# Adding up a head's four tiles on GpSimd ahead of the mean and variance matmuls

## The chip, the core and the metric

The kernel runs on 1 core of one Trainium2 chip. The metric is device time in microseconds, the median of several executions of the same program; three runs of the kernel before stand below.

## The reference

A decoder of two trunk layers is run on 256 prompt tokens and 8 x 8 new tokens (320 columns in all). In each layer one large projection feeds a retention branch of 4 heads and a causal convolution branch; their gated sum and a SwiGLU network follow. The change concerns the layer norm over the 512 values of each retention head:

```python
    o, r_new = retention_chunkwise(q, k, v, r0)
    o = layer_norm(o, ret_gn_gain.reshape(N_RET_HEADS, RET_DV))
...
    mu = jnp.mean(xf, axis=-1, keepdims=True)
    xc = xf - mu
    y = xc * lax.rsqrt(jnp.mean(xc * xc, axis=-1, keepdims=True) + EPS) * g
```

With 4 heads and 2 layers there are 8 such norms, each with one mean and one mean of squares.

## The kernel before

Tensors lie with features on the 128 partitions and the 320 tokens along the row. The weights come as units of 8 blocks of 128 x 128 in a ring of four buffers, fetched on SyncE's queue. ScalarE and VectorE split each unit into a high and a low part (`whi`, `wlo`), three units ahead of TensorE, and TensorE computes hi x hi, hi x lo and lo x hi for each block: 24 matmuls of 320 columns for a unit (`unit`, lines 405 to 422).

A head has 12 such units (queries, keys, values, gate). The rest of the retention work of a head, called late work, is threaded between the matmuls of the 12 units of the next head (for the last head of a layer, between the 8 units of the gate that follows). The function `late(l, hd, j, k)` on TensorE does it: at unit j, behind block k, it issues what the tables of positions name. `BACK_AT` (5, 7) transposes the new tokens' output back, `MEAN_AT` (6, 5) takes the mean, `VAR_AT` (7, 7) the mean of squares. All late results go through three PSUM banks `aux` in rotation, in a fixed order of 31 writes for each head.

The norm goes through four engines in turn. ScalarE copies the head's output into `oT`, 4 tiles of 128 x 320 (lines 808 and 821). TensorE multiplies the 4 tiles with `ones_v`, a matrix of 1/512, into one bank, which leaves the mean on all partitions (line 596). VectorE subtracts it from `oT` (`centre`, line 1116). ScalarE squares `oT` into `sqo`, also 4 tiles (line 826). TensorE multiplies these with `ones_v` (line 605). ScalarE turns the variance into `rstd` (lines 780 and 787), and VectorE normalises (line 1130). The matmuls of `ones_v` are in plain float32 and are recorded as two passes each.

GpSimd (POOL) has the states. A head's 16 states of 128 x 512 pass through two buffers of four, `state0` and `state1`, in four turns: once VectorE has updated a buffer (`update`, line 1098), GpSimd stores it, waits until the store has landed, and loads the turn after next into the same buffer (lines 299 and 257). It also stores the prompt's state (`rp_out`, line 311), runs the convolution taps of the new tokens before the first head, and sums convolution results for the convolution's own norm (`conv_pair_sum`, line 337, and `sum_of_squares`). Its queue is in order: an instruction that waits holds all behind it.

VectorE, besides the splits and the state updates, runs the prompt's convolution as taps (line 1067), spread over the units by tables; at units 5 and 6 of a head it does 2 and 3 of them, each of two instructions, before the centring. For the last head of a layer it also splits the gated heads into parts (`glo`, line 1032), which TensorE reads in the next stage.

Of the kernel before, what the change touches and what calls it, by code (L numbers as in the profile page):

```python
# [18 lines left out]
ALU = mybir.AluOpType  # L19
# [9 lines left out]
T = SEQ + DB * DS  # L29
HEADS = 4  # L30
# [19 lines left out]
SQS, SQ_RET, SQ_CONV, SQ_POST, SQ_FFN, SQ_POST2 = 44, 8, 12, 20, 28, 36  # L50
STATS, ST_X, ST_CMEAN, ST_CVAR, ST_POST, ST_FFN, ST_POST2 = 10, 1, 5, 6, 7, 8, 9
RSTDS, RS_RET, RS_CONV, RS_POST, RS_FFN, RS_POST2 = 9, 1, 5, 6, 7, 8
AUX_HEAD, AUX_ACT, AUX_DVE = 31, 9, 22
# [13 lines left out]
A_KT, A_KTS, A_S, A_V, A_VS, A_P, A_U, A_PU, A_U2, A_XT, A_MEAN, A_VAR = 0, 1, 2, 3, 6, 8, 10, 18, 20, 28, 29, 30  # L67
# [6 lines left out]
QUADS, QUAD = 4, 4  # L74
# [13 lines left out]
def program(nc, w, xin, consts, params, r_in, c_in, x_out, rp_out, rs_out, cp_out, cs_out):  # L88
    ctx = ExitStack()
    with ctx:  # L90
        def sem(name):
            return ctx.enter_context(nc.semaphore(name))
# [5 lines left out]
        def sb(name, *shape, dtype=F32, offset=None):  # L98
            where = at[0] if offset is None else offset
            if offset is None:  # L100
                at[0] += -(-4 * math.prod(shape) // 32) * 32
            return nc.alloc_sbuf_tensor_at(name, [P, *shape], dtype, offset=where)
# [17 lines left out]
        ones_v = sb("ones_v", P)  # L120
# [32 lines left out]
        pst = sb("pst", 2, DV)  # L153
# [4 lines left out]
        oT = sb("oT", 4, T)  # L158
# [5 lines left out]
        sqo = sb("sqo", 4, T)  # L164
# [17 lines left out]
        aux = bank[4:7]  # L182
# [6 lines left out]
        aux_done = sem("aux_done")  # L189
# [3 lines left out]
        sq_done = sem("sq_done")  # L193
        stat_read = sem("stat_read")
        rstd_done = sem("rstd_done")
        act_aux = sem("act_aux")
# [3 lines left out]
        pad_zeroed = sem("pad_zeroed")  # L200
        h_value, h_hi, h_ready = sem("h_value"), sem("h_hi"), sem("h_ready")
        dup_ready, k_signed, v_signed = sem("dup_ready"), sem("k_signed"), sem("v_signed")
        conv_sum = sem("conv_sum")
        g_hi, g_ready = sem("g_hi"), sem("g_ready")
        z_hi, z_ready = sem("z_hi"), sem("z_ready")
        m_hi, m_ready = sem("m_hi"), sem("m_ready")
# [19 lines left out]
        r_stored = [sem(f"r_stored{i}") for i in range(2)]  # L226
        pst_stored = sem("pst_stored")
# [27 lines left out]
        def _(pool):  # L255
            def load(l, j):
                pool.dma_start(state[j % 2][:, :, :], r_in[l * (HEADS * QUADS) + j]).then_inc(r_loaded[j % 2], 16)
# [35 lines left out]

            def head(l, hd, last):
                H = l * HEADS + hd
                def store(q):

                    pool.wait_ge(dve_aux, H * AUX_DVE + (5 + QUAD * (q + 1)))
                    pool.dma_start(rs_out[H * QUADS + q], state[q % 2][:, :, :]).then_inc(r_stored[q % 2], 16)  # L299

                def load_after(q):

                    pool.wait_ge(r_stored[q % 2], H * 32 + 16 * (q // 2 + 1))
                    load(l, hd * QUADS + q + 2)

                for q in range(2):
                    store(q)
                    load_after(q)

                pool.wait_ge(act_aux, H * AUX_ACT + 7)  # L310
                pool.dma_start(rp_out[H], pst[:, :, :]).then_inc(pst_stored, 16)
                store(2)
                store(3)
                if not last:
                    load_after(2)
                    load_after(3)

            def sum_of_squares(l):

                pool.tensor_tensor(sqz[:, 0:4, :], sqz[:, 0:4, :], sqz[:, 4:8, :], ALU.add).then_inc(conv_sum, 1)  # L320
                pool.wait_ge(conv_sum, l * 7 + 5)
                pool.tensor_tensor(sqz[:, 0:2, :], sqz[:, 0:2, :], sqz[:, 2:4, :], ALU.add).then_inc(conv_sum, 1)
                pool.wait_ge(conv_sum, l * 7 + 6)
                pool.tensor_tensor(sqz[:, 0, :], sqz[:, 0, :], sqz[:, 1, :], ALU.add).then_inc(conv_sum, 1)
# [23 lines left out]
            for l in range(DEPTH):  # L348
# [14 lines left out]
                for hd in range(HEADS - 1):  # L363
                    head(l, hd, False)
                conv_pair_sum(l, 1)
                head(l, HEADS - 1, True)
                conv_pair_sum(l, 2)
                conv_pair_sum(l, 3)
# [33 lines left out]
        def _(pe):  # L402
# [55 lines left out]
            def aux_free(H, pos, first=False):  # L458

                if pos >= 3:  # L460
                    who, n = READER[pos - 3]
                elif first:
                    return
                else:
                    who, n = READER[BEFORE[pos]]
                    H = H - 1
                if who == "act":
                    pe.wait_ge(act_aux, H * AUX_ACT + (n + 1))
                else:
                    pe.wait_ge(dve_aux, H * AUX_DVE + (n + 1))  # L470
# [119 lines left out]
            def late_mean(l, hd):  # L590
                H = l * HEADS + hd
                aux_free(H, A_MEAN)

                pe.wait_ge(act_aux, H * AUX_ACT + 8)
                for e in range(4):
                    mm = pe.matmul(aux[A_MEAN % 3][:, 0:T], ones_v[:, :], oT[:, e, :], start=(e == 0), stop=(e == 3))
                mm.then_inc(aux_done, 1)

            def late_var(l, hd):
                H = l * HEADS + hd  # L600
                aux_free(H, A_VAR)

                pe.wait_ge(sq_done, l * SQS + (hd + (SQ_RET + 1)))
                for e in range(4):
                    mm = pe.matmul(aux[A_VAR % 3][:, 0:T], ones_v[:, :], sqo[:, e, :], start=(e == 0), stop=(e == 3))
                mm.then_inc(aux_done, 1)

            def late(l, hd, j, k):

                at = (j, k)  # L610
                if at in ((0, 2), (0, 5)):
                    late_out(l, hd, (2, 5).index(k))
                if at == (0, 4):
                    late_within(l, hd)
                if at in QUERY_AT:
                    late_query(l, hd, QUERY_AT.index(at))
                if at in UPDATE_AT:
                    late_update(l, hd, UPDATE_AT.index(at) // 2, UPDATE_AT.index(at) % 2)
                if at in PROMPT_STATE_AT:
                    late_prompt_state(l, hd, PROMPT_STATE_AT.index(at))  # L620
                if at == BACK_AT:
                    late_back(l, hd)
                if at == MEAN_AT:
                    late_mean(l, hd)
                if at == VAR_AT:
                    late_var(l, hd)
# [27 lines left out]
            with pe.Fori(0, DEPTH) as l:  # L654
# [89 lines left out]
                for n in range(KT):  # L744
# [4 lines left out]
                    for p in range(3):  # L749
                        u = U_DOWN + 3 * n + p  # L750
                        unit(l, u // RING, u % RING, n % 4, tile_of(fhi, flo), k0=8 * p, n=min(8, FT - 8 * p),
                             start=(p == 0), stop=(p == 2),
# [712 lines left out]
```

## Time and profile before

| what | value |
|---|---|
| median of 3 runs | 1626.48 us (1625.97 to 1627.17) |
| the profiled execution | 1627.17 us, its span 1625.4 us |
| TensorE busy | 1559.7 us, 96% of the span |
| VectorE busy | 1133.8 us, 70% |
| ScalarE busy | 666.1 us, 41% |
| GpSimd busy | 285.8 us, 18% |
| mean granted TensorE clock | 0.989 of full speed |

The span runs from the first to the last instruction. Busy time counts work and not waits. The heads take about 72 us each, from 134 to 423 us in the first layer and from 930 to 1225 us in the second. In the timelines a row shows start and duration in us, the engine, the line, the operation, the tile written and the tiles read, the number of merged instructions, and in brackets the engine's idle time just before and what ended it.

### The profile page before, as it was taken

How to read it: one execution, taken by the hardware profiler on the slowest of the kernel's cores; microseconds unless marked ns; L12 is line 12 of the kernel's file. 1: busy time of each engine (PE TensorE's matmuls, PEld its weight loads, DVE VectorE, ACT ScalarE, POOL GpSimd, SP SyncE). 2: the span in 40 equal slices, each digit the busy share in tenths (PEclk: the TensorE clock that was granted, in tenths of full speed). 3: DMA queues.
4: the chain of work that ended last, by engine and by line, in shares of the span. 5: the costliest groups of instructions: out<-in, count | busy, mean ns of one | idle time of the engine just before them, and what ended most of it. 6: DMA issues, size and time to landing. Idle time of an engine off the chain costs nothing.

```text
span 1625.4 us, 28225 instructions
## 1 busy us (share of the span) xinstructions
PE 1559.7 (96%) x10008; PEld 1433.0 (88%) x10008; DVE 1133.8 (70%) x1684; ACT 666.1 (41%) x973; POOL 285.8 (18%) x257
## 2 busy tenths in 40 slices
PE   6988999999999999999989999999999999999997
PEld 5987878786899999999979979687779998999997
DVE  6999887887767577654456988779786675555544
ACT  4323434353455353433343335253445544444433
POOL 6971100001110019910000400001020100000000
PEclk8999999999999999999999999999999999999999
DMA  6444846556344424444435555647364442444443
GB/s 258 143 170 143 292 149 241 194 209 238 124 143 149 171 92 155 153 144 156 156 116 165 199 185 219 220 170 281 136 219 156 149 137 79 160 151 143 154 156 114
DMA packets 64562, 275.69 MB, mean 170 GB/s; under 512 B 7232, under 2 KB 7232, under 8 KB 55232
## 3 DMA queue, kind: packets, MB, share of 16 engines
q1 hardware_dynamic: 52560, 192.17, 34.7%
q0 software_dynamic: 11888, 82.04, 14.0%
q8 instruction: 66, 1.08, 0.3%
q14 instruction: 48, 0.39, 0.1%
HBM read 230.30 MB, written 43.89 MB: 169 GB/s over the span
## 4 chain that ended last, share of the span: by engine, by line
PE 77%; DVE 10%; issue 6%; DMA 4%; ACT 2%; DVEq 0%; POOL 0%; ACTq 0%
PE bank L414 22%; PE bank L416 21%; PE bank L415 21%; DMA rs_out<-state 3%; DVE wlo L1032 2%; DVE acc L1067 2%; PE bank L551 2%; DMA state<-r_in 2%; PE bank L448 1%; PE bank L586 1%; PE bank L568 1%; DVE state L1098 1%; PE bank L534 1%; PE bank L503 1%; DVE x L1336 1%
## 5 line engine op out<-in xcount | busy, mean ns | idle before, releaser
L414 PE MATMUL bank<-hhi,whi 128*128 128x320 f32 x2016 | 656.7, 326 | 11.8 <-DVE wlo L1032 9.2
L1032 DVE TENSOR_TENSOR wlo<-wring,whi 128x1024 fp32r<-128x1024 f32 x363 | 475.0, 1312 | 257.0 <-ACT whi L769 203.0
L416 PE MATMUL bank<-hhi,wlo 128*128 128x320 f32 x2016 | 624.8, 310 | 0.0
L415 PE MATMUL bank<-hlo,whi 128*128 128x320 f32 x2016 | 624.5, 310 | 0.0
L414 PEld LDWEIGHTS bank<-hhi,whi 128*128 128x128 f32 x2016 | 380.1, 189 | 73.1 <-issue 58.3
L415 PEld LDWEIGHTS bank<-hlo,whi 128*128 128x128 f32 x2016 | 380.7, 189 | 6.5 <-issue 3.8
L416 PEld LDWEIGHTS bank<-hhi,wlo 128*128 128x128 f32 x2016 | 380.1, 189 | 0.0
L769 ACT ACTIVATE whi<-wring 128x1024 fp32r<-128x1024 f32 x264 | 277.5, 1055 | 236.9 <-PE bank L416 236.5
L1067 DVE SCALAR_TENSOR_TENSOR acc<-up,par,acc 128x256 f32<-128x256 f32 x480 | 230.0, 544 | 0.0
L795 ACT ACTIVATE whi<-wring 128x1024 fp32r<-128x1024 f32 x96 | 101.4, 1056 | 99.6 <-PE bank L416 99.6
L799 ACT ACTIVATE sig<-bank 128x320 f32<-128x320 f32 x92 | 40.3, 438 | 209.0 <-PE bank L416 195.5
L414 PE MATMUL bank<-fhi,whi 128*128 128x320 f32 x352 | 111.9, 318 | 0.0
L415 PE MATMUL bank<-flo,whi 128*128 128x320 f32 x352 | 108.5, 308 | 0.0
L416 PE MATMUL bank<-fhi,wlo 128*128 128x320 f32 x352 | 108.5, 308 | 0.0
L1098 DVE SCALAR_TENSOR_TENSOR state<-state,con,bank 128x512 f32<-128x512 f32 x128 | 89.0, 744 | 12.8 <-PE bank L568 10.4
L299 POOL DMA_DIRECT2D rs_out<-state x32 | 17.3, 541 | 382.5 <-DVE state L1098 382.0
L391 POOL DMA_DIRECT2D par<-params x2 | 1.2, 578 | 469.9 <-DVE acc L1328 469.9
L414 PE MATMUL bank<-ghi,whi 128*128 128x320 f32 x256 | 79.1, 309 | 2.2 <-DVE glo L1032 2.2
L416 PE MATMUL bank<-ghi,wlo 128*128 128x320 f32 x256 | 78.9, 308 | 0.0
L415 PE MATMUL bank<-glo,whi 128*128 128x320 f32 x256 | 78.9, 308 | 0.0
L1353 DVE TENSOR_TENSOR tmp<-bank,sig 128x320 f32<-128x320 f32 x44 | 21.6, 492 | 70.8 <-ACT sig L799 70.8
L415 PEld LDWEIGHTS bank<-flo,whi 128*128 128x128 f32 x352 | 66.1, 188 | 1.1
(155 smaller groups left out, 2012.2 us busy)
## 6 DMA issues: line engine op xcount, KB each, us to landing
wring<-w SPq DMA_DIRECT2D x364, 512.0 KB, 3.3
state<-r_in POOLq DMA_DIRECT2D x32, 1024.0 KB, 7.0
rs_out<-state POOLq DMA_DIRECT2D x32, 1024.0 KB, 5.4
rp_out<-pst POOLq DMA_DIRECT2D x8, 512.0 KB, 7.6
us<-c_in POOLq DMA_DIRECT2D x2, 1216.0 KB, 5.8
cs_out<-us POOLq DMA_DIRECT2D x2, 1216.0 KB, 8.2
cp_out<-up POOLq DMA_DIRECT2D x2, 1144.0 KB, 4.6
con<-consts POOLq DMA_DIRECT2D x1, 1420.0 KB, 9.7
```

The lines of the kernel that those rows point to most:

```text
L299: pool.dma_start(rs_out[H * QUADS + q], state[q % 2][:, :, :]).then_inc(r_stored[q % 2], 16)
L414: pe.matmul(bank[g][:, 0:T], whi[j][:, k, :], hi, start=start and k == 0, stop=False)
L415: pe.matmul(bank[g][:, 0:T], whi[j][:, k, :], lo, start=False, stop=False)
L416: mm = pe.matmul(bank[g][:, 0:T], wlo[j][:, k, :], hi, start=False, stop=stop and k == n - 1)
L551: mm = pe.matmul(X[32 * i:32 * i + 2 * DS, :], qz[:, q % 2, q // 2 * QUAD + i, :], state[q % 2][:, i, :], start=False, stop=(q == QUADS - ...
L769: act.activation(whi[s][:, :, :], wring[s][:, :, :], ACT.Copy).then_inc(hi_done, 1)
L795: act.activation(whi[s][:, :, :], wring[s][:, :, :], ACT.Copy).then_inc(hi_done, 1)
L799: act.activation(dst, src, ACT.Sigmoid).then_inc(sig_done, 1)
L1032: return dve.tensor_tensor(dst, value, hi.bitcast(F32), ALU.subtract)
L1067: dve.scalar_tensor_tensor(out=out, in0=src, scalar=tap, in1=out, op0=ALU.mult, op1=ALU.add).then_inc(conv_step, 1)
L1098: dve.scalar_tensor_tensor(out=st, in0=st, scalar=con[:, ds(hd + C_CD, 1)], in1=aux[pos % 3][:, :], op0=ALU.mult, op1=ALU.add).then_inc(dv ...
L1353: dve.tensor_tensor(tmp[:, n % 4, :], bank[b][:, 0:T], sig[:, n % 4, :], ALU.mult).then_inc(ffn_step, 1)
```

## The change

TensorE's groups of four matmuls become one matmul each. GpSimd adds the four tiles first, in two steps of 640 and of 320 elements a partition, and writes the sum into the first tile of `sqo`; that is done once with `oT` for the mean, and once with the squares in `sqo` themselves. A semaphore `head_sum` counts the four additions of a head: each second addition waits for the first, and TensorE waits for the second. The additions of the mean stand behind the fourth store of the head, those of the squares at its end. The loads move too: the load behind the third store is now issued, with its wait for that store, ahead of the fourth store instead of behind it.

```diff
-                for q in range(2):
-                    store(q)
-                    load_after(q)
-
-                pool.wait_ge(act_aux, H * AUX_ACT + 7)
-                pool.dma_start(rp_out[H], pst[:, :, :]).then_inc(pst_stored, 16)
-                store(2)
-                store(3)
-                if not last:
-                    load_after(2)
-                    load_after(3)
-
+                for q in range(QUADS):
+                    pool.wait_ge(dve_aux, H * AUX_DVE + (5 + QUAD * (q + 1)))
+                    pool.dma_start(rs_out[H * QUADS + q], state[q % 2][:, :, :]).then_inc(r_stored[q % 2], 16)
+                    if q == QUADS - 1:
+
+                        pool.wait_ge(act_aux, H * AUX_ACT + 8)
+                        pool.tensor_tensor(sqo[:, 0:2, :], oT[:, 0:2, :], oT[:, 2:4, :], ALU.add).then_inc(head_sum, 1)
+                        pool.wait_ge(head_sum, H * 4 + 1)
+                        pool.tensor_tensor(sqo[:, 0, :], sqo[:, 0, :], sqo[:, 1, :], ALU.add).then_inc(head_sum, 1)
+                    if not (last and q >= 2):
+
+                        pool.wait_ge(r_stored[q % 2], H * 32 + 16 * (q // 2 + 1))
+                        load(l, hd * QUADS + q + 2)
+                    if q == 1:
+
+                        pool.wait_ge(act_aux, H * AUX_ACT + 7)
+                        pool.dma_start(rp_out[H], pst[:, :, :]).then_inc(pst_stored, 16)
+
+                pool.wait_ge(sq_done, l * SQS + (hd + (SQ_RET + 1)))
+                pool.tensor_tensor(sqo[:, 0:2, :], sqo[:, 0:2, :], sqo[:, 2:4, :], ALU.add).then_inc(head_sum, 1)
+                pool.wait_ge(head_sum, (l * HEADS + hd) * 4 + 3)
+                pool.tensor_tensor(sqo[:, 0, :], sqo[:, 0, :], sqo[:, 1, :], ALU.add).then_inc(head_sum, 1)
...
-                pe.wait_ge(act_aux, H * AUX_ACT + 8)
-                for e in range(4):
-                    mm = pe.matmul(aux[A_MEAN % 3][:, 0:T], ones_v[:, :], oT[:, e, :], start=(e == 0), stop=(e == 3))
-                mm.then_inc(aux_done, 1)
+                pe.wait_ge(head_sum, H * 4 + 2)
+                pe.matmul(aux[A_MEAN % 3][:, 0:T], ones_v[:, :], sqo[:, 0, :], start=True, stop=True).then_inc(aux_done, 1)
...
-                pe.wait_ge(sq_done, l * SQS + (hd + (SQ_RET + 1)))
-                for e in range(4):
-                    mm = pe.matmul(aux[A_VAR % 3][:, 0:T], ones_v[:, :], sqo[:, e, :], start=(e == 0), stop=(e == 3))
-                mm.then_inc(aux_done, 1)
+                pe.wait_ge(head_sum, H * 4 + 4)
+                pe.matmul(aux[A_VAR % 3][:, 0:T], ones_v[:, :], sqo[:, 0, :], start=True, stop=True).then_inc(aux_done, 1)
```

GpSimd's queue for one head, from the prompt's state store on, before (state_95 and state_96 are the two state buffers):

```order
L311 DMA rp_out<-pst 128x1024 [waits act_aux]
L299 DMA rs_out<-state_95 128x2048 [waits dve_aux]
L299 DMA rs_out<-state_96 128x2048 [waits dve_aux]
L257 DMA state_95<-r_in 128x2048 [waits r_stored0]
L257 DMA state_96<-r_in 128x2048 [waits r_stored1]
L299 DMA rs_out<-state_95 128x2048 [waits dve_aux]
```

The same stretch after the change:

```order
L313 DMA rp_out<-pst 128x1024 [waits act_aux]
L299 DMA rs_out<-state_95 128x2048 [waits dve_aux]
L257 DMA state_95<-r_in 128x2048 [waits r_stored0]
L299 DMA rs_out<-state_96 128x2048 [waits dve_aux]
L303 TENSOR_TENSOR sqo<-oT 128x640 [waits act_aux]
L305 TENSOR_TENSOR sqo<-sqo 128x320 [waits head_sum]
L257 DMA state_96<-r_in 128x2048 [waits r_stored1]
L316 TENSOR_TENSOR sqo<-sqo 128x640 [waits sq_done]
L318 TENSOR_TENSOR sqo<-sqo 128x320 [waits head_sum]
L299 DMA rs_out<-state_95 128x2048 [waits dve_aux]
```

Four additions are new; the load of state_95 stands before the store of state_96, and the load of state_96 stands between the two pairs of additions. The last row of each is the first store of the next head.

TensorE at the second group, between the last matmul of unit 7 and the first of unit 8 (`whi_53` is a buffer of the weight ring), before:

```order
L416 MATMUL bank<-hhi,wlo_60 128x320
L470 REGISTER_ALU
L603 REGISTER_ALU [waits dve_aux]
L605 MATMUL bank<-sqo,ones_v 128x320 [waits sq_done]
L605 MATMUL bank<-sqo,ones_v 128x320 x3
L642 REGISTER_ALU
L409 REGISTER_ALU [waits v_copied]
L414 MATMUL bank<-hhi,whi_53 128x320 [waits lo_done]
```

and after:

```order
L417 MATMUL bank<-hhi,wlo_60 128x320
L471 REGISTER_ALU
L603 MATMUL bank<-sqo,ones_v 128x320 [waits head_sum,dve_aux]
L639 REGISTER_ALU
L410 REGISTER_ALU [waits v_copied]
L415 MATMUL bank<-hhi,whi_53 128x320 [waits lo_done]
```

Three of four matmuls are gone, and the wait on ScalarE's squares (`sq_done`) has become one on GpSimd's sums.

## Rows read from the trace of the kernel before

**Rows 1.** The page: busy us (share of the span) of each engine; the chain's shares.

```profile
PE 1559.7 (96%) x10008; PEld 1433.0 (88%) x10008; DVE 1133.8 (70%) x1684; ACT 666.1 (41%) x973; POOL 285.8 (18%) x257
...
PE 77%; DVE 10%; issue 6%; DMA 4%; ACT 2%; DVEq 0%; POOL 0%; ACTq 0%
```

**Rows 2.** Table by stages (us, busy by engine, clock, DMA), one head.

```profile
134.00:206.00 72.00, 70.11 (x430) 57.53 (x429) 62.04 (x115) 29.00 (x46) 4.84 (x9) 1.00 0.65 228
```

**Rows 3.** Chain of waits in order of time: start us, us, what.

```profile
188.99 2.15 PE bank L596 x8
```

**Rows 4.** Timeline of TensorE: start, duration, line, operation [idle before].

```profile
188.83 2.31 PE L596 MATMUL bank<-oT,ones_v 128*128 128x320 f32 x8
...
195.37 2.31 PE L605 MATMUL bank<-sqo,ones_v 128*128 128x320 f32 x8
```

**Rows 5.** Timeline of ScalarE, same head.

```profile
186.38 0.45 ACT L821 ACTIVATE oT<-bank 128x128 f32<-128x128 f32 x2 [3.02 <-PE bank L578]
...
193.33 1.27 ACT L826 ACTIVATE sqo<-oT 128x1280 f32<-128x1280 f32 x1
```

**Rows 6.** Timeline of GpSimd, same head, and one row of another.

```profile
187.00 0.53 POOL L299 DMA_DIRECT2D rs_out<-state  x1 [5.43 <-DVE state L1098]
...
187.52 0.53 POOL L257 DMA_DIRECT2D state<-r_in  x1
...
192.86 0.54 POOL L257 DMA_DIRECT2D state<-r_in  x1 [4.80 <-DMA rs_out<-state]
...
1057.96 0.53 POOL L257 DMA_DIRECT2D state<-r_in  x1 [1.02 <-DMA rs_out<-state]
```

**Rows 7.** Timeline of VectorE, same head.

```profile
186.62 1.67 DVE L1067 SCALAR_TENSOR_TENSOR acc<-up,par,acc 128x256 f32<-128x256 f32 x4
...
189.34 2.46 DVE L1067 SCALAR_TENSOR_TENSOR acc<-up,par,acc 128x256 f32<-128x256 f32 x6
...
191.72 1.48 DVE L1116 TENSOR_TENSOR oT<-oT,bank 128x1280 f32<-128x1280 f32 x1
...
203.33 1.23 DVE L1032 TENSOR_TENSOR wlo<-wring,whi 128x1024 fp32r<-128x1024 f32 x1 [3.53 <-ACT whi L795]
```

**Rows 8.** Timeline of GpSimd, last head of the first layer.

```profile
404.11 1.59 POOL L337 TENSOR_TENSOR pairs<-pairs,acc 128x640 f32<-128x640 f32 x1
...
415.68 5.56 POOL L337 TENSOR_TENSOR pairs<-pairs,acc 128x640 f32<-128x640 f32 x1 [9.98 <-DVE acc L1067]
...
421.32 1.01 POOL L370 TENSOR_TENSOR pairs<-pairs 128x320 f32<-128x320 f32 x1
```

**Rows 9.** Timeline of VectorE, last head of the first layer.

```profile
403.18 3.21 DVE L1067 SCALAR_TENSOR_TENSOR acc<-up,par,acc 128x256 f32<-128x256 f32 x4
...
410.61 1.48 DVE L1116 TENSOR_TENSOR oT<-oT,bank 128x1280 f32<-128x1280 f32 x1
...
415.52 4.29 DVE L1032 TENSOR_TENSOR glo<-go,ghi 128x1280 fp32r<-128x1280 f32 x3
```

**Rows 10.** Timeline of TensorE, last head of the first layer.

```profile
413.45 2.42 PE L605 MATMUL bank<-sqo,ones_v 128*128 128x320 f32 x8 [1.36 <-ACT sqo L826]
...
425.77 0.41 PE L414 MATMUL bank<-ghi,whi 128*128 128x320 f32 x1 [1.10 <-DVE glo L1032]
```

**Rows 11.** Timeline of TensorE: three waits elsewhere.

```profile
254.45 1.05 PE L551 MATMUL bank<-state,qz 128*16 128x512 f32 x8 [1.78 <-DMA state<-r_in]
...
301.17 0.50 PE L568 MATMUL bank<-vst,kst 32*128 32x512 f32 x2 [1.12 <-DVE state L1098]
...
826.79 6.67 PE L455 MATMUL bank<-sq,ones_d 128*128 128x320 f32 x16 [4.80 <-ACT sq L1025]
```

**Rows 12.** Table by stages, around those waits; PEclk is the granted clock.

```profile
252.00:258.00 6.00, 4.22 (x26) 2.23 (x24) 3.84 (x7) 0.93 (x2) 0.54 (x1) 1.00 0.87 335
...
824.25:831.00 6.75, 4.21 (x8) 2.85 (x9) 0.83 (x1) 0.94 (x3) 0.00 (x0) 0.50 0.19 72
...
301.90:305.30 3.40, 3.40 (x14) 1.06 (x12) 3.40 (x8) 0.00 (x0) 0.54 (x1) 0.51 0.63 247
```

More of the change, by code:

```diff
@@ L202, in program @@
         dup_ready, k_signed, v_signed = sem("dup_ready"), sem("k_signed"), sem("v_signed")
-        conv_sum = sem("conv_sum")
+        head_sum, conv_sum = sem("head_sum"), sem("conv_sum")
         g_hi, g_ready = sem("g_hi"), sem("g_ready")
@@ L295, in head @@
                 H = l * HEADS + hd
-                def store(q):
+                for q in range(QUADS):
                     pool.wait_ge(dve_aux, H * AUX_DVE + (5 + QUAD * (q + 1)))
                     pool.dma_start(rs_out[H * QUADS + q], state[q % 2][:, :, :]).then_inc(r_stored[q % 2], 16)
-                def load_after(q):
-                    pool.wait_ge(r_stored[q % 2], H * 32 + 16 * (q // 2 + 1))
-                    load(l, hd * QUADS + q + 2)
-                for q in range(2):
-                    store(q)
-                    load_after(q)
-                pool.wait_ge(act_aux, H * AUX_ACT + 7)
-                pool.dma_start(rp_out[H], pst[:, :, :]).then_inc(pst_stored, 16)
-                store(2)
-                store(3)
-                if not last:
-                    load_after(2)
-                    load_after(3)
+                    if q == QUADS - 1:
[13 more added lines that the diff above has]
+                pool.tensor_tensor(sqo[:, 0, :], sqo[:, 0, :], sqo[:, 1, :], ALU.add).then_inc(head_sum, 1)
             def sum_of_squares(l):
```

## The prediction, made before the changed kernel ran

> **What bounds the kernel now.** I read the page's busy shares and its chain first: TensorE is busy for 96% of the span and carries 77% of the chain that ended last; GpSimd (POOL) is busy for 18% [rows 1]. The table by stages says the same of one head of the retention part: in 72 us TensorE works 70.11, VectorE 62.04 and GpSimd 4.84 [rows 2]. So work taken from TensorE is worth its full time, unless TensorE then waits, and GpSimd has room. The question is only whether GpSimd's sums are ready when TensorE reaches the two matmul groups. For that I read the chain in order of time and the timelines of the four engines through one head. The eight heads run almost alike: the two matmul groups start 6.54 us apart in six of them, 8.1 us apart in the last head of each layer.
>
> **What is removed.** The mean group and the square group are 4 matmuls each, recorded as 8 passes, and each holds 2.15 us of the chain, 0.269 us a pass (the mean's row stands in [rows 3]; the square group at 195.54 reads the same). One matmul is 2 passes, 0.54 us. Each group gives back 1.61 us, and 16 groups 25.8 us. That is the whole possible gain.
>
> **What is added to the first sum.** In the head at 184 to 205 us, ScalarE finishes the last part of oT at 186.38 + 0.45 = 186.83 [rows 5] and TensorE starts the mean at 188.83 [rows 4]. Two microseconds lie between. GpSimd issues the store of the fourth state at 187.00 and is free at 187.53 [rows 6]. Its new order puts the load of the third buffer ahead of that store; in this head it was issued at 187.52 without idle time, so its store had landed and the move costs nothing. In one head of eight that load sat idle for 1.02 us and went out at 1057.96 [rows 6]; there the sum begins some 2 us later, which the second wait (below) swallows. The first addition has 640 elements. The trace shows one in the very place where the new one stands, behind the fourth store of the last head: 404.11, 1.59 us [rows 8]. The second has 320: 1.01 us at 421.32 [rows 8]. With 0.1 us between dependent additions: 187.55 + 1.6 + 0.1 + 1.0 = 190.2, or 191.5 if VectorE's running operation must end first. TensorE thus waits 1.4 to 2.7 us where it saves 1.61. By itself that is about even.
>
> **What the addition does to VectorE.** This decides. The conv taps are two-input operations on SBUF, 1.67 us for a group of four [rows 7]. The same group took 3.21 us at 403.18, with the 1.59 us addition inside it [rows 9]: VectorE lost the addition's whole time, 1.54. In the other direction the addition at 415.68 took 5.56 us beside VectorE's operations that began at 415.52 [rows 8, 9]. The two engines exclude each other here. So the first sum takes 1.54 + 1.0 = 2.5 us from VectorE just ahead of the centring. VectorE has no slack there: taps, a weight split, taps and the centring at 191.72 follow each other without idle time [rows 7]. Centring moves to 194.2 and ends at 195.7.
>
> The Trainium skill (SBUF — State Buffer, Who interferes with whom) says a GpSimd operation and a two-input VectorE operation on SBUF take turns in full, the one issued first holding the port. The trace agrees (4 taps, 1.67 to 3.21 us).
>
> **The second sum.** ScalarE squares oT in 1.27 us behind the centring [rows 5]: 195.7 to 197.0. Then GpSimd: 197.0 + 1.6 + 0.1 (and up to one tap, 0.4, since VectorE is in its taps again) + 1.0, ready at about 200.05. TensorE started this group at 195.37 [rows 4]. It starts 4.68 later and is 1.61 shorter: **3.1 us later for each head**. The wait at the mean lies inside this, since both groups are on one chain from oT to the variance. The load whose wait stands between the two sums on GpSimd's queue went out at 192.86 [rows 6], so it is through well before 197. Behind the sums are only the next head's stores, which wait for state updates two units into that head. Behind TensorE's wait stand the next units' matmuls, so the delay is paid in full; VectorE's own loss of 5 us per head is covered by its idle 3.53 us ahead of 203.33 [rows 7] and the later start of all that TensorE feeds.
>
> **Last head of a layer.** GpSimd also has the convolution's pair sums here. Centring was at 410.61 [rows 9] and only the 320 addition is new ahead of it, as the pair sum at 404.11 moves back: 411.6, ends 413.1, squares to 414.4, sums to 417.6. TensorE was at 413.45 [rows 10]: 4.2 - 1.6 = 2.6 us. But behind the second sum now come two pair additions and a last one, 1.6 + 1.6 + 1.0 us, beside VectorE's taps, three splits of the gated heads and the normalisation, which TensorE awaits at 425.77 (it waits 1.10 there) [rows 10]. From the end of the weight split VectorE has 2.4 + 4.3 + 3.6 us of its own and 6.8 us of GpSimd's additions; before, the latter were 2.6. With a start 1.0 later and 4.2 more held, TensorE gets its rows 5.2 us later; its own delay of 2.6 and what the clock costs lie inside that. I take **5.2 us**.
>
> **The clock.** TensorE's four idle microseconds can cost more. After 4.80 us of idle the granted clock was 0.50, the lower level of 1.2 GHz, over 824.25 to 831.00, and 16 passes took 6.67 us [rows 11, 12]. After only 1.12 us of idle at 301.17, in a stretch of small matmuls, it was 0.51 until 305.30 [rows 11, 12]. That stretch is 3.4 us; in dense matmuls at half rate such a stretch loses 1.7 us. After 1.78 us of idle at 254.45 it stayed at 1.00 [rows 11, 12], and part of a fall can lie inside the idle time. Bounds: 0 and 3.4 us a head (a fall after each of the two waits); I take 1.2 for an ordinary head, by the nearest row, the wait of 4.80. In the last head it hides behind VectorE's lateness and is already in the 5.2.
>
> **Sum.** 6 x (3.1 + 1.2) + 2 x 5.2 = 25.8 + 10.4 = 36.2 us. The profiled execution took 1627.17 us (span 1625.4), so 1663.4 in its own terms; it was the slowest of the three runs, 0.7 above their median. The forecast on the median 1626.48 is **1663 us**.
>
> Bounds of the unknown prices, per head: the exclusion costs VectorE between nothing and 5 us; each of four additions may wait for one more VectorE operation, 0.6 us on average by half a split of 1.23 us [rows 7], 2.4 in all; the clock 0 to 3.4. The floor, with no exclusion: centring stays at 191.72, squares end at 194.60 [rows 5], sums at 197.35, so 1.98 - 1.61 = +0.4 us; 1.0 in the last heads; +4.4 in all. The ceiling: 6 x (3.1 + 2.4 + 3.4) + 2 x (5.2 + 2.4 + 2.0) = +73 us.
>
> One sentence on a page's price: the Trainium skill (GPSIMD Engine Reference, Performance versus the Vector engine) has 4497 ns for an add of 2048 elements, an estimate by that rate is 1.4 and 0.7 us for our sizes, and the sum would be about 8 us lower (0.5 us for each pair of additions); the rows have 1.59 and 1.01.
>
> **The rivals.**
> 1. *Chain as above, clock never falls.* 6 x 3.1 + 2 x 5.2 = 29 us: 1655. For it: the 1.78 us wait ahead of 254.45, which left the clock at 1.00 [rows 11, 12]; against it: the 4.80 us wait. Chance 0.27.
> 2. *No exclusion that matters*, VectorE's taps absorb it: 1631 (+4.4). Against it: 1.67 to 3.21 us in rows 7 and 9. Chance 0.09.
> 3. *Sums are hidden, the gain arrives*: if GpSimd's additions end before TensorE comes, both waits vanish and 25.8 us go: 1601, faster. The place is the 1.3 us from the end of the fourth store's issue (187.53) to the mean (188.83) and the 0.77 us from the squares (194.60) to TensorE (195.37); it decides if both additions together take less than these. GpSimd's low share speaks for it; 1.59 + 1.01 against 0.77 speaks against it. With the waits partly repaid elsewhere some of it might remain. Chance 0.05.
> 4. *Queues and turns go worse*: each addition waits for VectorE as the one at 415.68 did, the clock falls after each wait, or the load's wait for the store (order changed, transfers shared with other state blocks) reaches past the squares and holds the second sum. The store at 187.00 landed by 192.86; it would have to take 4 us more. 6 x 7 + 2 x 9 = 60 us: 1686. Chance 0.19.
>
> The forecast itself has 0.40. A measurement of this kernel tells a difference of 0.2%, 3 us. Faster than that: 0.05, rival 3 alone. Within it: 0.05, the lower half of rival 2. Slower: the rest, 0.90. The range leaves out rivals 2 and 3 and the upper tail of 4: 1636 to 1692.
>
> **What would show it.** In the new profile the first matmul after oT should wait 1.4 to 2.7 us on GpSimd's 320 addition, the second 3.6 to 4.9 us; VectorE's tap groups ahead of the centring should take 2.5 us more than 1.67 + 2.46; the centring should begin about 7.4 us after ScalarE's oT, not 4.9; the granted clock should dip behind most of the second waits; TensorE should wait some 4 us or more for the gated rows in each layer's last head. The forecast is wrong if VectorE's taps keep their times (then the centring stays and rival 2 comes), if the additions at this place are much shorter than 1.59 and 1.01, or if the load between the sums turns out to be what the second sum waits for.

## The result and the profile after

The changed kernel takes 1676.14 us (median of 4 runs, 1673.67 to 1679.14) against 1626.22 us: a ratio of 1.0307, 95% interval 1.0291 to 1.0323. That is 50 us slower, where the forecast said 37, inside its range of 1636 to 1692. The rest of this section asks where 50 us come from, and why not 37.

The page of the changed kernel, the shares of the chain that ended last, answers to the second row of [rows 1]. Below it are the three TensorE rows of its table of waits that have to do with the sums (engine, line, what it waited for: us in total, times, longest).

```profile
PE 71%; DVE 11%; DMA 7%; issue 7%; POOL 2%; ACT 2%; DVEq 0%; ACTq 0%; POOLq 0%
```

```profile
PE bank L603 <- POOL sqo L318: 43.8, 8, 7.1
PE bank L596 <- POOL sqo L305: 15.4, 8, 3.0
PE bank L569 <- DVE state L1095: 14.4, 14, 1.5
...
PE bank L552 <- DMA state<-r_in: 0.7, 3, 0.4
```

TensorE now waits 59.2 us for GpSimd's sums, in 16 waits, 2.7 us at these places before; 25.8 us of matmuls are gone. That makes 30.7 us. The third row is a wait that was there before (13.7 us then). In the last one a little is repaid: the waits for loaded states were 4.3 us. The surprise is in the first line. The chain's share of DMA went from 4% to 7%, and no step of the forecast's sum has a transfer in it.

The timelines of the first head say which transfer. These are GpSimd's rows of the changed kernel, to be held against [rows 6]:

```profile
186.50 0.53 POOL L257 DMA_DIRECT2D state<-r_in  x1 [4.97 <-DMA rs_out<-state]
187.02 0.53 POOL L299 DMA_DIRECT2D rs_out<-state  x1
187.57 1.58 POOL L303 TENSOR_TENSOR sqo<-oT 128x640 f32<-128x640 f32 x1
189.23 0.93 POOL L305 TENSOR_TENSOR sqo<-sqo 128x320 f32<-128x320 f32 x1
197.76 0.57 POOL L257 DMA_DIRECT2D state<-r_in  x1 [7.60 <-DMA rs_out<-state]
198.35 3.03 POOL L316 TENSOR_TENSOR sqo<-sqo 128x640 f32<-128x640 f32 x1
201.46 0.92 POOL L318 TENSOR_TENSOR sqo<-sqo 128x320 f32<-128x320 f32 x1
```

VectorE and ScalarE, same head ([rows 7] and [rows 5]):

```profile
186.56 3.88 DVE L1064 SCALAR_TENSOR_TENSOR acc<-up,par,acc 128x256 f32<-128x256 f32 x4
...
193.88 1.48 DVE L1113 TENSOR_TENSOR oT<-oT,bank 128x1280 f32<-128x1280 f32 x1
...
198.78 1.21 DVE L1029 TENSOR_TENSOR wlo<-wring,whi 128x1024 fp32r<-128x1024 f32 x1
199.92 3.54 DVE L1064 SCALAR_TENSOR_TENSOR acc<-up,par,acc 128x256 f32<-128x256 f32 x4
```

```profile
195.38 1.27 ACT L823 ACTIVATE sqo<-oT 128x1280 f32<-128x1280 f32 x1 [2.00 <-DVE oT L1113]
```

And TensorE ([rows 4]), with the stretch of low clock behind the second wait in the table by stages (the last columns are granted clock, DMA share and GB/s):

```profile
190.30 0.78 PE L596 MATMUL bank<-sqo,ones_v 128*128 128x320 f32 x2 [1.37 <-POOL sqo L305]
...
202.53 1.41 PE L603 MATMUL bank<-sqo,ones_v 128*128 128x320 f32 x2 [7.05 <-POOL sqo L318]
```

```profile
199.75:206.40 6.65, 3.87 (x12) 3.51 (x13) 3.71 (x5) 2.39 (x7) 2.56 (x2) 0.50 0.73 237
```

Read in order. The fourth store is issued at 187.02, at the same time as before the change, but 0.5 us behind a load of 1 MB; before, that load stood behind the store. The two additions for the mean take 1.58 and 0.93 us, and VectorE's four taps take 3.88 us instead of 1.67. The centring moves from 191.72 to 193.88, the squares end at 196.65. Here GpSimd should begin. It stands in the wait of the last load for the landed store until 197.76: the store took 10.7 us from issue to that point, and 5.9 before (9.9 to 11.0 us in the six heads that have this load). The addition of the squares then takes 3.03 us: VectorE's weight split at 198.78 runs its usual 1.21 us first, and the taps at 199.92 take 3.54 us where GpSimd's additions share their time. TensorE idles 7.05 us, its clock falls to 0.50, the lower level, at 199.75, while it still waits, and of the 6.65 us at that level it works 3.87.

The eight waits at the second sum lie between 2.94 and 7.05 us. In the six ordinary heads the squares' addition starts 1.5 to 2.6 us after ScalarE has ended, 11.8 us in all, each time right behind the load that had waited for the store.

The clock's part can be read at a place further on that no sum touches, the state update in the next head, where both kernels wait the same 1.12 us for VectorE. Before it stood at 228.32, now:

```profile
235.80 0.50 PE L569 MATMUL bank<-vst,kst 32*128 32x512 f32 x2 [1.12 <-DVE state L1095]
```

That is 7.5 us later. The first head's waits less the matmuls saved are 1.37 + 7.05 - 3.22 = 5.2. The other 2.3 us are put down to the clock; half of the 3.87 us worked at 0.50 would be 1.9. If each of the eight heads loses some 2 us so (an estimate from this one head), 30.7 + 17 - 3.6 = 44 of the 47.2 us between the spans are told; 3 stay open.

### The profile page after: what moved, and what is told of

It is laid out like the page before. It is cut to its first block, busy times and chain, and to the rows that moved or that the text cites. A ratio compares the mean times of both kernels' runs of the same rounds, so it can differ in the third digit from the quotient of the medians.

```text
span 1672.6 us, 28065 instructions
## 1 busy us (share of the span) xinstructions
PE 1552.1 (93%) x9912; PEld 1429.0 (85%) x9912; DVE 1165.7 (70%) x1684; ACT 665.8 (40%) x973; POOL 327.8 (20%) x289
## 4 chain that ended last, share of the span: by engine, by line
PE 71%; DVE 11%; DMA 7%; issue 7%; POOL 2%; ACT 2%; DVEq 0%; ACTq 0%; POOLq 0%
PE bank L415 20%; PE bank L417 20%; PE bank L416 19%; DMA rs_out<-state 7%; DVE wlo L1029 2%; DVE acc L1064 2%; DVE state L1095 2%; PE bank L587 1%; PE bank L552 1%; PE bank L449 1%; POOL sqo L316 1%; PE bank L535 1%; PE bank L504 1%; DVE x L1333 1%; PE bank L435 1%
## 5 line engine op out<-in xcount | busy, mean ns | idle before, releaser
L415 PE MATMUL bank<-hhi,whi 128*128 128x320 f32 x2016 | 664.4, 330 | 11.7 <-DVE wlo L1029 9.1
L415 PEld LDWEIGHTS bank<-hhi,whi 128*128 128x128 f32 x2016 | 386.1, 192 | 73.1 <-issue 58.9
L416 PEld LDWEIGHTS bank<-hlo,whi 128*128 128x128 f32 x2016 | 386.2, 192 | 7.5 <-issue 5.4
L417 PEld LDWEIGHTS bank<-hhi,wlo 128*128 128x128 f32 x2016 | 385.3, 191 | 0.0
L1064 DVE SCALAR_TENSOR_TENSOR acc<-up,par,acc 128x256 f32<-128x256 f32 x480 | 260.9, 607 | 0.0
```

The lines of the kernel that those rows point to most:

```text
L415: pe.matmul(bank[g][:, 0:T], whi[j][:, k, :], hi, start=start and k == 0, stop=False)
L416: pe.matmul(bank[g][:, 0:T], whi[j][:, k, :], lo, start=False, stop=False)
L417: mm = pe.matmul(bank[g][:, 0:T], wlo[j][:, k, :], hi, start=False, stop=stop and k == n - 1)
L1064: dve.scalar_tensor_tensor(out=out, in0=src, scalar=tap, in1=out, op0=ALU.mult, op1=ALU.add).then_inc(conv_step, 1)
```

## The experiments

**1. The fourth store first.** GpSimd's rows as in the changed kernel, but with the transfers in the old order. In these shortened listings `store(2)` and `store(3)` are the third and fourth store, `load_after(q)` waits until store q has landed and loads into its buffer, and `add oT` and `add squares` are the two pairs of additions:

```diff
-store(2); load_after(2); store(3); add oT; load_after(3); add squares
+store(2); store(3); add oT; load_after(2); load_after(3); add squares
```

> The changed kernel with only GpSimd's transfer order put back: third store, fourth store, the two additions for the mean, then the loads of both buffers, then the additions of the squares. Theory: in the changed kernel the fourth store is issued 0.5 us behind a 1 MB load and lands 9.9 to 10.7 us after its issue (5.9 us before the change); the wait for it stands between the two pairs of additions and holds the second pair 1.7 to 2.6 us beyond the squares in six heads. With the store ahead of the load it lands in about 6 to 8 us, the wait is over before the squares are ready, and some 2 us come back in each of six heads, plus some of the low-clock time behind: 1660 to 1666 us. Rival, turns with VectorE alone: the additions are late because VectorE's operations hold the port; the transfer order has no part and the time stays within 3 us of 1676.

Measured: 1661.83 us, ratio to the kernel before 1.0232 (1.0200 to 1.0264). GpSimd's timeline, and one row of VectorE's:

```profile
186.95 0.53 POOL L298 DMA_DIRECT2D rs_out<-state  x1 [5.42 <-DVE state L1105]
...
190.04 0.57 POOL L257 DMA_DIRECT2D state<-r_in  x1
191.54 0.54 POOL L257 DMA_DIRECT2D state<-r_in  x1 [0.93 <-DMA rs_out<-state]
196.67 1.54 POOL L313 TENSOR_TENSOR sqo<-sqo 128x640 f32<-128x640 f32 x1 [4.59 <-ACT sqo L833]
198.29 0.92 POOL L315 TENSOR_TENSOR sqo<-sqo 128x320 f32<-128x320 f32 x1
```

```profile
196.34 4.34 DVE L1074 SCALAR_TENSOR_TENSOR acc<-up,par,acc 128x256 f32<-128x256 f32 x6
```

The store has landed by 191.54, 4.6 us after its issue. GpSimd is free 4.59 us before the squares, and TensorE waits 3.94 us in this head, 3.1 less than in the changed kernel. Half of that is the hold itself (the addition starts 0.1 us behind the squares, not 1.7). The other half follows from it: the addition now comes in among short taps, which give way to it, and takes 1.54 us; the late one met the weight split and took 3.03. Fourteen microseconds are back, as the transfer theory said.

**2. The sums first.** The order of the change, but the last load behind the squares' additions:

```diff
-store(3); add oT; load_after(3); add squares
+store(3); add oT; add squares; load_after(3)
```

> The changed kernel with one row moved: the additions of the squares stand ahead of the last load and its wait for the fourth store; the load of the third buffer stays ahead of the fourth store as in the change. Theory (the wait for the landed store holds the second pair of additions): the same gain as with the transfer order put back, 1660 to 1666 us, although the store still lands late, 10 us after its issue. If the late store hurts in another way (the next head's loads, the weights), it stays above 1668. Rival, turns with VectorE alone: within 3 us of 1676.

Measured: 1660.81 us (4 runs, 1657.76 to 1672.42), 1.0236 (1.0186 to 1.0287).

**3. Both.**

```diff
-store(2); load_after(2); store(3); add oT; load_after(3); add squares
+store(2); store(3); add oT; load_after(2); add squares; load_after(3)
```

> Both at once: fourth store ahead of the load, and the additions of the squares ahead of the last load's wait. Theory: each alone removes the whole hold, so the two together give no more than either, 1660 to 1666 us, and what is left against 1626 is the chain of additions, VectorE's lost time and the clock: about 3 us a head of chain and 1 to 2 of clock. Rival: the two are separate costs and add, under 1655 us.

Measured: 1662.64 us, 1.0231 (1.0201 to 1.0260). The three are the same within their spread. In the second the store still lands late (10.1 us after its issue in the first head; median of all stores 6.4 us against 5.1 in the first experiment) and that costs nothing that these runs can tell, since no addition of the squares stands behind the wait. Nor does the longer wait at the mean: in the second experiment TensorE's waits for the two sums are 14.9 and 27.4 us, in the first 10.8 and 32.9, so what one adds comes off the other. The cost is then one thing: a wait for a transfer ahead of the additions on an in-order queue, made long by a load put ahead of the store. It is worth about 14 us of the 50.

The Trainium skill (DMA: Bandwidth & Descriptors, Issuing engines are not separate DMA queues) says that transfers run on the same 16 DMA engines and interleave, whoever starts them. The trace agrees: a store 0.5 us behind a load of the same size needed 10.7 us, one 0.5 us ahead of it 5.9 (the kernel before), and one 3.1 us ahead of it 4.6 (experiment 1).

**4. Both, and TensorE kept busy in the wait.** To the kernel of experiment 3:

```diff
+for _ in range(14):
+    pe.matmul(aux[A_VAR % 3][:, 0:P], ones_d[:, :], ones_d[:, :], start=True, stop=True)
 pe.wait_ge(head_sum, H * 4 + 4)
```

> As both at once, and TensorE runs 14 matmuls of 128 columns into the bank of the variance ahead of its wait for the second sum (about 3.2 us at full clock, within a wait of some 4 us; they leave the result as it is). Theory that the clock is a cost of its own: the changed kernel's clock is 0.50 from 199.75 to 206.40 us, of which TensorE works 3.9 us, so 2 us a head are lost behind the wait; with the fill the mean granted clock goes from about 0.975 to above 0.985 and the time falls by 8 to 14 us against both at once. Rival, the low clock lies inside waits for other engines and costs nothing: the same time within 2 us, whatever the clock does.

Measured: 1654.39 us, 1.0166 (1.0132 to 1.0200), 8.3 us less than experiment 3 (the intervals just stand apart); its mean granted clock is 0.984 against 0.979 in the profiled executions. That is the low end of what was expected. The same stretch of the table by stages, first experiment 3, then this one:

```profile
197.00:204.50 7.50, 3.56 (x12) 3.13 (x12) 7.50 (x11) 4.52 (x9) 2.98 (x3) 0.71 0.61 215
```

```profile
197.00:204.50 7.50, 6.77 (x51) 6.42 (x50) 7.50 (x12) 5.19 (x12) 2.99 (x3) 1.00 0.62 217
```

In each head 28 more passes run (they are part of the 51) and the time falls: about 1 us a head was the clock and no wait. It is a lower bound for the clock's cost, as the falls that have other causes stay, and the wait that is left is 0.73 us in the first head.

**5. VectorE's taps two units later.** To experiment 3:

```diff
-HEAD_TAPS = (4, 0, 4, 0, 2, 2, 3, 3, 2, 0, 0, 0)
+HEAD_TAPS = (4, 0, 4, 0, 2, 2, 0, 3, 5, 0, 0, 0)
```

> As both at once (fourth store first, squares' additions ahead of the last load; 1662.6 us), with the three convolution taps that VectorE runs just ahead of the centring moved two units later, where it sat idle for 3.5 us before the change; the same taps in all. Theory (VectorE's lost 2.5 us are on the path from oT to the variance): the centring begins when the mean is there, about 2.3 us sooner, and six heads save about 2 us each and some of the clock: 1644 to 1652 us; the wait for the second sum falls from 4.1 to about 2 us in those heads. Rival (the additions' own 2.6 us and the handovers are the whole of the delay, VectorE's part is covered): within 3 us of 1662.6.

Measured: 1644.61 us, 1.0116 (1.0089 to 1.0143), 18 us less than experiment 3, for the same work in another order. VectorE's timeline and TensorE's:

```profile
192.18 1.21 DVE L1039 TENSOR_TENSOR wlo<-wring,whi 128x1024 fp32r<-128x1024 f32 x1
193.31 1.47 DVE L1123 TENSOR_TENSOR oT<-oT,bank 128x1280 f32<-128x1280 f32 x1
...
196.37 4.36 DVE L1074 SCALAR_TENSOR_TENSOR acc<-up,par,acc 128x256 f32<-128x256 f32 x6
```

```profile
192.12 0.78 PE L606 MATMUL bank<-sqo,ones_v 128*128 128x320 f32 x2 [1.30 <-POOL sqo L309]
199.40 0.78 PE L613 MATMUL bank<-sqo,ones_v 128*128 128x320 f32 x2 [2.10 <-POOL sqo L315]
```

The centring follows the mean's matmul by 1.2 us instead of 3.6, and the second wait is 2.10 us instead of 3.94. VectorE's lateness ahead of the centring was on the path. In the kernel before, the centring began 0.6 us behind the end of the mean's matmuls (191.14 and 191.72), so the same move could give little there; it was not run. TensorE's waits for the two sums are 9.7 us shorter than in experiment 3 (32.3 against 42.0); how much of the rest of the 18 us is the clock (0.985 against 0.979) was not separated. VectorE's last row also shows the exclusion again: six taps take 4.36 us beside GpSimd's additions, 2.46 without [rows 7].

**6 and 7. One sum alone.** Experiment 6 has GpSimd add only `oT` (the variance keeps its four matmuls), experiment 7 only the squares (the mean keeps its four). The loads are left out of the listing: both stand at the end in experiment 6; in experiment 7 one stands ahead of the additions and one behind.

```diff
-store(3); add oT; add squares
+store(3); add oT                # experiment 6
+store(3); add squares           # experiment 7
```

> One part alone: GpSimd adds the four tiles for the mean only; the variance keeps its four matmuls; fourth store ahead of the loads. By my working the mean's own group is even (wait 1.4 us, 1.6 us saved) but VectorE's centring is 2.2 us later and TensorE waits for ScalarE's squares where it hardly waited before: about +1.3 us a head, +10 us with the last heads, and up to 6 of clock: 1632 to 1642 us. Rival (each sum costs what it makes TensorE wait, less 1.6 us, and the two do not touch each other): the mean alone gives 1624 to 1627.

Measured: 1645.21 us (1640.69 to 1653.52), 1.0127 (1.0096 to 1.0158): slower than both theories. TensorE's waits:

```profile
PE bank L613 <- ACT sqo L834: 17.9, 8, 3.4
...
PE bank L605 <- POOL sqo L309: 10.1, 8, 1.4
```

The mean's own waits, 10.1 us, are less than the 12.9 us that its matmuls give back. The loss is in the other row. At the square group, which this kernel left alone, TensorE waits 17.9 us for ScalarE's squares, and 2.7 us in the kernel before, because the centring is late. By waits alone this kernel should lose 10.1 + 17.9 - 2.7 - 12.9 = 12.4 us; it lost 19, and its mean granted clock is 0.983 against 0.989. What makes up the other 7 us was not separated.

> The other part alone: GpSimd adds the squares only, ahead of the last load; the mean keeps its four matmuls. The centring is where it was before the change, so the sum is ready 2.7 us behind the squares and TensorE starts the variance about 2.1 to 2.5 us later and is 1.6 us shorter: +0.5 to +0.9 us a head, and some of clock: 1628 to 1637 us. The parts would then add up to 12 to 28 us against the 37.8 of both at once: the missing part is the two on one chain and the longer wait that lowers the clock. Rival (independent parts): this one alone costs over 30 us, since the mean costs nothing.

Measured: 1637.26 us, 1.0067 (1.0048 to 1.0086), at the edge of what was expected. TensorE waits 19.0 us for the squares' sum, 2.0 us in each ordinary head, and 12.9 come back. The two parts alone cost 19 + 11 = 30 us, both together (experiment 3) 38. That both cost more than the sum of the parts is not shown, as the three intervals together allow some 8 us either way. What is shown is that neither sum pays for itself alone, and that the mean's, which looked even, is the dearer one.

**8. A version meant to beat both.** Mean as before the change. The squares are added by GpSimd only for the first three heads of a layer, behind the fourth store and the third buffer's load and ahead of the last one, and TensorE takes their one matmul five blocks later. ScalarE makes two of its copies for the next head ahead of `rstd` instead of behind it:

```diff
+VAR_LATE = (8, 4)
...
-if at == VAR_AT:
+if at == (VAR_AT if hd == HEADS - 1 else VAR_LATE):
     late_var(l, hd)
...
-if j == 8 and not first:
-    late(l, hd - 1, 8)
 for t0, n, buf in ((2, 2, kdup), (4, 4, vdup)):
+    if n == 4 and not first:
+        late(l, hd - 1, 8)
```

> A version meant to beat both: the mean keeps its four matmuls; GpSimd adds the squares of the first three heads of each layer, and TensorE takes the one matmul of their variance at block 4 of the next unit, 2.2 us later than before, where by the trace the sum is ready (197.4 to 197.7 us against 197.6). ScalarE makes the two copies for the doubled keys ahead of the variance's logarithm, so that they are in time. The last head of a layer is as before the change. If the delay is all in the chain of additions, six heads gain up to 1.6 us each: 1615 to 1622 us. Rival (VectorE's taps and splits, delayed by 2.6 us a head, or the later rstd come onto the path): 1626 or more.

Measured: 1620.72 us (12 runs, 1613.79 to 1635.05) against 1626.09. The ratio is 0.9983, interval 0.9960 to 1.0006, so a gain is likely but not shown: the medians are 5.4 us apart, of the 9.7 that six heads could give, but three of the twelve runs, at 1630.76 to 1635.05 us, are slower than every run of the kernel before. In the first head of the profiled execution the sum's rows are

```profile
197.26 0.81 PE L609 MATMUL bank<-sqo,ones_v 128*128 128x320 f32 x2
```

```profile
194.34 1.84 POOL L318 TENSOR_TENSOR sqo<-sqo 128x640 f32<-128x640 f32 x1 [6.63 <-ACT sqo L835]
196.26 0.94 POOL L320 TENSOR_TENSOR sqo<-sqo 128x320 f32<-128x320 f32 x1
```

GpSimd ends at 197.20 and TensorE starts at 197.26 with no wait before it, and TensorE's table of waits has none for GpSimd's sums in the whole kernel. It is the same delegation as in the change, and TensorE no longer waits for it, because the consumer was moved by as much as the sum takes. VectorE still pays (its six taps take 4.41 us beside the additions). The later matmul and ScalarE's new order without the delegation were not run, so the 5.4 us are not divided between them.

## Why the prediction was right, and where its steps were off

**What was removed** came as forecast: 2 passes for 8 in each of the 16 groups, 0.27 us a pass at full clock.

**The first sum** came as forecast. Ready at 190.16 (190.2 to 191.5 forecast), TensorE's wait 1.37 us (1.4 to 2.7); over the eight heads it is 1.3 to 3.0. The load moved ahead of the store did delay the mean in the second head of both layers, where I had counted one head in all: the wait was 3.0 us there, 1.3 in experiment 1.

**VectorE's loss** was right in kind and place. Centring at 193.88, forecast 194.2. Experiment 5 shows that it is on the path.

**The second sum is the step that failed.** I wrote that the load between the two pairs of additions is "through well before 197", from its row at 192.86 in the kernel before. That row belongs to a store issued ahead of the load. The change puts the load first, and I had priced that move by one question only, whether the load itself has to wait. The store that then shares the DMA engines with it landed 4.9 us later, and this reached past the squares. TensorE's waits, forecast at 3.6 to 4.9 us, came to 2.9 to 7.1. It was in rival 4, which said that the store "would have to take 4 us more"; it took 4.9. Experiments 1 to 3 put the price at 14 us. That part of rival 4 came on top of the forecast's own mechanism, at a smaller price than its 1686.

The price of the new order stood in the trace of the kernel before. A head's second store is issued right behind a load there:

```profile
164.00 0.54 POOL L257 DMA_DIRECT2D state<-r_in  x1 [3.81 <-DMA rs_out<-state]
164.61 0.53 POOL L299 DMA_DIRECT2D rs_out<-state  x1
175.11 0.53 POOL L257 DMA_DIRECT2D state<-r_in  x1 [9.97 <-DMA rs_out<-state]
```

It took 10.5 us to the end of the wait for it. With that row in place of the one at 192.86, the fourth store, issued at 187.0, lands at 197.5, behind the squares at 197.0.

**The chain without that hold** was oversized. Experiment 1 has it clean: TensorE starts the second group at 199.35, not 200.05, so 199.35 - 195.37 - 1.61 = 2.4 us a head, not 3.1. The additions are a little shorter (0.93 and 1.54) and the centring a little earlier than I had it.

**The clock** was undersized. I took 1.2 us an ordinary head, between nothing and the 1.7 of one stretch and with no working of its own; the reading at 235.80 gives 2.3. In experiment 1 the same matmul stands at 232.33, 4.0 us later than before, with 1.31 + 3.94 - 3.22 = 2.0 us of net waits, so 2.0 us are the clock's although the wait is shorter by 3 us. I had let the fall lie partly inside the idle time; it began late in the wait and lasted past it. The clock rows say the same: 0.50 from 199.75 to 206.40, of which 2.75 us lie in the wait. Experiment 4 takes 8.3 us back.

**The last heads** were oversized. From the mean's place in the fourth head (425.93 after its wait is taken off, 405.39 before: 20.5 us late) to the gated rows that TensorE awaits (450.04 against 425.77 in [rows 10]: 24.3 us late) the first layer's last head cost 3.7 us, not 5.2. Its VectorE rows are as crowded as forecast:

```profile
434.13 5.62 DVE L1064 SCALAR_TENSOR_TENSOR acc<-up,par,acc 128x256 f32<-128x256 f32 x6
439.68 6.33 DVE L1029 TENSOR_TENSOR glo<-go,ghi 128x1280 fp32r<-128x1280 f32 x3
445.93 1.00 DVE L1127 SCALAR_TENSOR_TENSOR tmp<-oT,par,rstd 128x320 f32<-128x320 f32 x2
```

but TensorE's wait there stayed at 1.05 us, where some 4 were forecast, as TensorE itself was late by nearly as much. The second layer's last head gives the same 3.7 us.

**The sum again.** 20.5 us late after three heads of the first layer is 6.8 a head, against 4.3 forecast; 3.7 for the last against 5.2. Twice (20.5 + 3.7) is 48.5 us of the span's 47.2. The forecast's 1663 is near what the kernel takes without the unforeseen hold (1660.8 to 1662.6 in experiments 1 to 3); there the chain (6 x 0.7 us) and the last heads (2 x 1.5 us), sized too high, and the clock (6 x 0.8 us), sized too low, largely cancel. That nearness is luck. So is part of the place within the range, which was wide enough to hold a step that had been put at nothing.

The rivals: the clock falls in and behind the long waits, and experiment 4 gains by holding it up, so the first is out. The second, that VectorE absorbs the exclusion, is out by experiment 5. The third, that the gain arrives, needed the additions to fit into 0.77 us behind the squares; they take 2.5 to 2.6 in experiment 1. In experiment 8 the waits do vanish, by another way, and some of the gain probably arrives.

## What to carry to other kernels

Work moved from a busy engine to an idle one is worth its time only if its result is ready when the busy engine comes for it: count the handover and the helper's own duration against the gap between producer and consumer, and if it does not fit, move the consumer, as experiment 8 did. A row of the trace gives a transfer's time for the order in which transfers were issued; when a change reorders them, that row no longer prices the wait, and an addition put behind such a wait on an in-order queue inherits it. And a delay early in a chain is paid at its end, as experiment 6 shows, where the sum that looked even cost 15 us of waiting at a group that the edit had not touched.

## What the runs showed of the hardware

- A 1 MB store issued 0.5 us behind a 1 MB load took 10.7 us to the end of GpSimd's wait for it (10.5 in a like place of the kernel before); issued 0.5 us ahead of the load it took 5.9 us, and 3.1 us ahead of it 4.6 us.
- GpSimd and two-input operations of VectorE on SBUF exclude each other in both directions. Four taps took 3.88 us with 2.51 us of additions beside them, 1.67 alone. The same addition of 640 elements took 1.54 us among short taps, which were held up for it (4.34 us for six, 2.46 alone), and 3.03 us where a weight split of 1.21 us ran ahead of it. The Trainium skill (SBUF — State Buffer, Who interferes with whom) says the later one is blocked in full; the 3.88 us agree with that to 0.3 us.
- In a wait of 7.05 us TensorE's granted clock fell to 0.50 and stayed there for 6.65 us, of which 2.75 were still idle. In a kernel where the same wait was 3.94 us (experiment 3) the clock was 0.71 over 7.5 us around its end; a filler of 14 small matmuls ahead of the wait kept it at 1.00 there, and that kernel was 8.3 us faster.
